# A 31-tap depthwise convolution on TensorE: four taps per matmul, four 32-column strips

### What does this kernel compute?

```python
def causal_dwconv(x, w, b=None):   # y[t] = sum_k w[k] x[t-K+1+k], per channel
    ...
glu = cf_a * jax.nn.sigmoid(cf_b)
c = causal_dwconv(glu, cf_conv_w[l], cf_conv_b[l])   # 31 taps
c = jax.nn.silu(layernorm(c, cf_ln_g[l], cf_ln_b[l]))
y_cf = c @ w_cf_out[l].astype(dt)
```

### Which lines change?

For each chunk of 128 channels and each of its four groups of 32, 16 DMA transfers copy `G` with token shifts 0 to 3 to the four quarters of the partitions. A matmul contracts over 128 partitions, 32 channels times 4 shifts, and writes 32 output channels; four groups write four strips of 32 columns of one PSUM bank, and eight steps of four tokens cover 32 taps, the last with weight zero. The weights of a chunk are made by one VectorE product. The stacked inputs have two buffers, so the transfers for chunk 2 wait for the matmuls of chunk 0, and those for chunk 3 for chunk 1. In the layer norm, one of two temporaries is now overwritten in place. The tap weights are laid out on the host to suit.

```diff
-            G = AR.alloc([4, 1054], BF16)
+            G = AR.alloc([4, 1056], BF16)
...
-            DG31R = Rot("dg31", [31, 128], BF16)
+            DG31R = Rot("dg31", [4, 8, 32], BF16)
+            XSR = Rot("xs", [4, 1052], BF16)
...
+            S.op("dve", lambda e: e.memset(G[:, :, 1054:1056], 0.0), ["ast0", "ast1"], ["gpad"])
+            stacks = []
+
+            def stack_shifts(j):
+                xs, xsr = XSR.get()
+                for s_ in range(4):
+                    for g in range(4):
+                        S.dma("sp", lambda e, s_=s_, g=g: e.dma_start(
+                            out=xs[s_ * 32:(s_ + 1) * 32, g, :], in_=G[g * 32:(g + 1) * 32, j, s_:s_ + 1052]),
+                            "xs" + xsr[-1], reads=["g%dh" % j, "g%d_0" % j, "g%d_1" % j, "gpad"], writes=[xsr])
+                dg, dgr = DG31R.get()
+                wv = PV[:, PV_CFW + j * 32:PV_CFW + (j + 1) * 32]
+                S.op("dve", lambda e: e.tensor_tensor(
+                    out=dg.rearrange("p a b c -> p (a b) c"), in0=wv.unsqueeze(2).to_broadcast([128, 32, 32]),
+                    in1=CST[:, C_IDS:C_IDS + 32].unsqueeze(1).to_broadcast([128, 32, 32]), op=ALU.mult), ["cst", "pv"], [dgr])
+                stacks.append((xs, xsr, dg, dgr))
...
-            dgc = dg31_build(0)
             for j in range(4):
-                dgn = dg31_build(j + 1) if j + 1 < 4 else None
-                dg, dgr = dgc
+                if j == 0:
+                    stack_shifts(0)
+                    stack_shifts(1)
+                elif j < 3:
+                    stack_shifts(j + 1)
+                xs, xsr, dg, dgr = stacks[j]
                 for pt in range(2):
                     p, pr = pf()
-                    MM([(p, dg[:, k, :], G[:, j, pt * 512 + k:pt * 512 + k + 512], k == 0, k == 30) for k in range(31)],
-                       [dgr + "_%d" % k for k in range(31)] + ["g%dh" % j, "g%d_0" % j, "g%d_1" % j], [pr])
+                    MM([(p[g * 32:(g + 1) * 32, :], dg[:, g, r_, :], xs[:, g, pt * 512 + 4 * r_:pt * 512 + 4 * r_ + 512], r_ == 0, r_ == 7)
+                        for r_ in range(8) for g in range(4)], [dgr, xsr], [pr])
...
-                    t2, t2r = t2R_.get()
-                    TT(t2, pn_, t, ALU.add, [pnr, tr], [t2r])
-                    ACT(ACFT[:, j, sl], t2, AF.Silu, [t2r, "pv"], ["acft%d" % pt],
+                    TT(t, pn_, t, ALU.add, [pnr, tr], [tr])
+                    ACT(ACFT[:, j, sl], t, AF.Silu, [tr, "pv"], ["acft%d" % pt],
```

More of the change, by code:

```diff
@@ L19 @@
 ENGS = ("pe", "act", "dve", "pool", "sp")
[L21 to L24, removed]
+PV_MIXPRE, PV_FFNPRE, PV_SCW, PV_CFW, PV_CFB, PV_LNG, PV_LNB, PV_FGW, PV_FVW = 0, 8, 16, 28, 156, 160, 164, 168, 234
+NPV = 300
+C_ID, C_DM, C_XI, C_ZS, C_GC, C_IDS = 0, 128, 640, 896, 1152, 1154
+NCST = 1186
 class Sched:
@@ L220, in prep_pv @@
     cfw = np.asarray(inp["cf_conv_w"][l], np.float32)
-    pv[:, PV_CFW:PV_CFW + 124] = cfw.reshape(31, 4, 128).transpose(2, 1, 0).reshape(128, 124)
+    cfp = np.zeros((32, 512), np.float32)
+    cfp[:31] = cfw
+    pv[:, PV_CFW:PV_CFW + 128] = cfp.reshape(8, 4, 4, 4, 32).transpose(1, 4, 2, 3, 0).reshape(128, 128)
     pv[:, PV_CFB:PV_CFB + 4] = fm(inp["cf_conv_b"][l], 4)
@@ L233, in make_consts @@
     cst[:, C_ID:C_ID + 128] = np.eye(128)
+    cst[:, C_IDS:C_IDS + 32] = np.tile(np.eye(32), (4, 1))
     gam = 1.0 - np.exp2(-5.0 - np.arange(4))
@@ L282, in alloc @@
             ap = ap.bitcast(F32)
+        if len(shape) == 4:
+            return ap.rearrange("p (a b c d) -> p a b c d", a=shape[0], b=shape[1], c=shape[2])
         if len(shape) == 2:
@@ L323, in build @@
     PSB = nc.alloc_psum_tensor("PSB", [128, 2, 1024], BF16)
-    AR = Arena(nc, S, 85 * 1024)
+    AR = Arena(nc, S, 87 * 1024)
     ident_f = CST[:, C_ID:C_ID + 128]
@@ L703, in build @@
                 CP(GH[:, j, :], G[:, j, 1024:1054], ["g%d_1" % j, "g%dh" % j], ["gh%d" % j])
[L704 to L709, removed]
-            dgc = dg31_build(0)
-            for j in range(4):
-                dgn = dg31_build(j + 1) if j + 1 < 4 else None
-                dg, dgr = dgc
+            for j in range(4):
+                if j == 0:
[4 more added lines that the diff above has]
+                xs, xsr, dg, dgr = stacks[j]
                 for pt in range(2):
                     p, pr = pf()
-                    MM([(p, dg[:, k, :], G[:, j, pt * 512 + k:pt * 512 + k + 512], k == 0, k == 30) for k in range(31)],
-                       [dgr + "_%d" % k for k in range(31)] + ["g%dh" % j, "g%d_0" % j, "g%d_1" % j], [pr])
+                    MM([(p[g * 32:(g + 1) * 32, :], dg[:, g, r_, :], xs[:, g, pt * 512 + 4 * r_:pt * 512 + 4 * r_ + 512], r_ == 0, r_ == 7)
+                        for r_ in range(8) for g in range(4)], [dgr, xsr], [pr])
                     bias = PV[:, PV_CFB + j:PV_CFB + j + 1]
@@ L721, in build @@
                     ACT(CSQ[:, j, pt * 512:(pt + 1) * 512], p, AF.Square, [pr, "pv"], ["csq%d_%d" % (j, pt)], bias=bias)
-                dgc = dgn
             rowA = AR.alloc([512], F32)
@@ L727, in build @@
             tR = Rot("lnt", [512], F32)
-            t2R_ = Rot("lnt2", [512], F32)
             for pt in range(2):
```

### What did one profiled run look like?

How to read it: one execution, slowest core, us unless ns; L and a number is a source line. 1 busy time by engine, 2 the same in 40 slices (tenths; PEclk the granted TensorE clock), 3 DMA queues, 4 the chain that set the end, 5 groups by cost and what they waited for, 6 DMA issues and landing times.

```text
span 3394.3 us, 41546 instructions; the slowest of 8 cores (3382.3 to 3394.3 us)
## 1 busy us (share of the span) xinstructions
PE 2760.2 (81%) x12476; PEld 1257.4 (37%) x12724; DVE 1414.1 (42%) x4445; ACT 1030.6 (30%) x1825; POOL 151.2 (4%) x290
## 2 busy tenths in 40 slices
PE   3688796697897979898966879777879796979797
PEld 1333343343343434343432324333324343434343
DVE  3423445424454343434343334553334543434343
ACT  1421322422223232323234132323132332323232
POOL 0000000000001000000000000000000010101010
PEclk9899897798898989898977979888989898989898
DMA  6030333030427552525231204231114292626251
GB/s 177 16 54 13 76 66 70 2 67 1 87 49 125 87 87 50 89 49 94 52 72 21 47 13 92 38 72 35 33 37 81 44 167 58 112 51 106 56 100 44
DMA packets 51274, 219.60 MB, mean 65 GB/s; under 512 B 5104, under 2 KB 5360, under 8 KB 43888
## 3 DMA queue, kind: packets, MB, share of 16 engines
q0 software_dynamic: 41184, 187.71, 31.3%
q1 hardware_dynamic: 9872, 29.21, 2.6%
HBM read 396.21 MB, written 8.39 MB: 119 GB/s over the span
## 4 chain that ended last, share of the span: by engine, by line
PE 71%; DVE 11%; issue 7%; ACT 6%; DMA 3%; DVEq 0%; SPq 0%; ACTq 0%; POOLq 0%
PE PSF L402 70%; ACT arena L384 4%; DVE arena L387 2%; DVE arena L396 2%; DVE arena L391 2%; DMA RING<-wst 1%; PE PSB L406 1%; DVE RS L396 1%; ACT HT L384 1%; DVE arena L411 1%; DMA PVt<-pv 1%; DMA out<-X 1%; DVE SMALL L599 1%; ACT SMALL L410 1%; DVE SMALL L411 0%
## 5 line engine op out<-in xcount | busy, mean ns | idle before, releaser
L402 PE MATMUL PSF<-HT,RING 128*128 128x512 bf16 x6016 | 1418.1, 387 | 72.9 <-ACT arena L384 33.0
L384 ACT ACTIVATE arena<-PSF 128x512 bf16<-128x512 f32 (+2 forms) x1024 | 610.2, 597 | 1533.2 <-PE PSF L402 1236.3
L402 PE MATMUL PSF<-arena 128*128 128x512 bf16 (+2 forms) x3796 | 859.9, 372 | 167.3 <-DVE arena L387 68.8
L402 PEld LDWEIGHTS PSF<-HT,RING 128*128 128x128 bf16 x6144 | 608.3, 99 | 825.9 <-issue 130.3
L387 DVE TENSOR_TENSOR arena<-PSF,arena 128x512 f32<-128x512 f32 (+1 forms) x592 | 403.3, 690 | 679.4 <-PE PSF L402 447.4
L402 PEld LDWEIGHTS PSF<-arena 128*128 128x128 bf16 (+1 forms) x3868 | 368.2, 98 | 614.3 <-issue 189.3
L391 DVE TENSOR_SCALAR arena<-CST,PVt 128x128 bf16<-128x128 f32 x1600 | 330.5, 279 | 68.0 <-PE PSF L402 68.0
L406 PE MATMUL PSB<-IDB,arena 128*128 128x128 bf16 x704 | 94.6, 298 | 300.3 <-DVE arena L391 243.9
L356 POOL DMA_DIRECT2D RING<-wst x264 | 139.5, 529 | 3166.6 <-PE PSF L402 1501.1
L399 DVE COPY FH<-arena 128x2 bf16<-128x2 bf16 x352 | 60.5, 172 | 375.0 <-ACT arena L384 373.8
L402 PE MATMUL PSF<-arena,RING 128*128 128x512 bf16 x752 | 196.0, 380 | 0.8
(11 more groups left out here) (49 smaller groups left out, 845.1 us busy)
## 6 DMA issues: line engine op xcount, KB each, us to landing
RING<-wst POOLq DMA_DIRECT2D x192, 512.0 KB, 5.5
RING<-wst POOLq DMA_DIRECT2D x32, 1152.0 KB, 8.3
RING<-wst POOLq DMA_DIRECT2D x24, 1024.0 KB, 7.9
RING<-wst POOLq DMA_DIRECT2D x16, 768.0 KB, 6.4
arena<-wst POOLq DMA_DIRECT2D x22, 512.0 KB, 9.7
X<-x SPq DMA_DIRECT2D x4, 2048.0 KB, 20.6
arena<-rope SPq DMA_DIRECT2D x16, 512.0 KB, 8.5
out<-X SPq DMA_DIRECT2D x4, 2048.0 KB, 7.0
```

What stands on the lines that cost most here:

```text
L384: S.op("act", lambda e: e.activation(out=out, in_=in_, func=func, **kw), r, w)
L402: S.pe([(lambda e, o=o, a=a, b=b, s0=s0, s1=s1: e.matmul(o, lhsT=a, rhs=b, start=s0, stop=s1)) for (o, a, b, s0, s1) in specs], r, w)
```

### How fast was the old version?

| what | before |
|---|---|
| time, median of 3 runs | 3403.13 us |
| lowest run | 3402.18 us |
| span of the profiled execution, slowest core | 3394.3 us |
| spans of the 8 cores | 3382.3 to 3394.3 us |
| TensorE matmul busy | 2760.2 us, 81% |
| VectorE busy | 1414.1 us, 42% |
| ScalarE busy | 1030.6 us, 30% |
| chain that ended last, TensorE's share | 71% |

### Faster or slower?

The edit saved 3.0% of the run time.

The changed kernel took 3300.47 us (median), against 3402.65 us for the kernel before, run beside it: a ratio of 0.9703 with a 95% interval of 0.9685 to 0.972. It is 3.0% faster, 102 us.

What follows compares the result with a forecast made beforehand. TensorE was taken to set the convolution's length, with transfers limiting each stage's second half after the change. About 37 us saved per stage, four times, 148 us, gave 3255 us, range 3210 to 3335 us.

Steps and rivals of the forecast that it cites:

- The main cause: Convolution stage: matmuls writing four different strips were taken as likely to run side by side, at three to four times.
- The speed of the strips: Convolution matmuls: with overlap of three to four times, a chunk needs about 4.6 us in place of 13.4.
- The mis-sized term: Stacking of convolution inputs: 16 transfers per chunk on one queue, up to 6 us of issue and 3 us of landing.
- The clock after the waits: TensorE in the convolution after each wait: a lower clock, for which little was added, with no figure given.
- The way to no change: Convolution strips run one after another, 55 us; only about 5 us a stage saved; 3395 us; within 2% given 0.11.

### Why was the prediction right in its direction and too large in its size?

**The main cause was named and is shown.** The prediction took the four 32-column strips to run side by side. They do: 32 matmuls of 512 columns take 1.73 us at full clock, against 6.90 us when all of them are sent into one strip with everything else unchanged. That kernel took 3388.8 and 3392.3 us; the changed one takes 3300.5 and the one before 3402.7. So about 90 of the 102 us come from the strips. The rest of the change brings 9 to 12 us: a shorter start of the stage, since one VectorE product replaces 31 diagonals and TensorE idles 3.3 us where it idled 8.1, less what the layer norm loses.

**The speed of the strips was put too low.** The forecast gave a chunk of 128 channels 4.6 us, a factor of about three. At full clock a chunk takes 3.5 us (7.09 us for two), a factor of four. The forecast took three to four from four matmuls of 64 rows and 128 columns that run in 0.29 us together. That row shows less: one of them takes 0.21 us, and at 216 ns for 512 columns the next follows 0.054 us later, so four take about 0.27 us two at a time and 0.37 us one after another. A factor above two was a guess, and it came out well. On the page "TensorE: Matmul & The Clock Gate", section "Measured speedup vs the span model", the Trainium skill gives 2.38 for three column strips; no run here has three, and four strips reach 6.90 / 1.73, 4.0.

**The mis-sized term was the issue of the transfers.** The forecast gave the 16 transfers that stack a chunk's inputs up to 6 us of issue and 3 us of landing, from a larger load that held the queue for 0.37 us. An issue of these took 0.575 us (median), and with four buffers, so that the queue never waited for one, it needed 0.70 us per transfer. For chunk 2 the 16 issues took about 10.9 us, the landing 2.0 us. So chunk 2 came 12.5 us after chunk 0 had freed its buffer (272.1 to 284.57), not 9, and chunk 3 10 us after chunk 2, not 6. The buffer that chunk 3 was to wait for was free when chunk 1's matmuls ended, at 275.4 us; its transfers stood behind those of chunk 2 on the queue until 283 us. With half of the issues of these chunks on GpSimd's queue the kernel took 3249.8 and 3255.2 us, about the 3255 us forecast, and the stage fell from 35.8 to 26.0 us. With four buffers in place of two and one queue it took 3276.7 to 3287.3 us. The queue's issue was thus the larger limit, the late release of the buffers the smaller one. The Trainium skill says on the page "DMA: Bandwidth & Descriptors", section "Rules for kernel authors", that spreading transfers over several engines' queues saves only the issue time of the sequencer. The trace agrees: the issue time was what TensorE waited for, with the DMA engines 45% busy on average.

**The clock after the waits was noticed and sized a little too small.** "I add little for a lower clock": in the first of the four convolution stages the granted clock averaged 0.56 over chunk 2, after a wait of 9.1 us, and 0.55 over chunk 3, and they took 6.4 and 6.5 us where 3.5 was possible. Chunk 2's share of this is hidden, since TensorE then still waited 3.66 us for chunk 3's inputs. Chunk 3's reaches the end of the stage: 1.9 us more than the 4.6 forecast here, 0.4 to 0.7 us more in the other three stages of that core.

Together the stage was forecast to end 37 us earlier and ended 28 us earlier (113 us over four stages), 35 us less over four stages. Most of that is the queue: in that first stage chunk 3 began 29.5 us after the start of TensorE's wait, where the forecast's figures give 23.0 (an end at 294, less 4.6 for the chunk, less the start at 266.4), so 6.5 of about 8 us are its late inputs and 1.9 its slower clock.

**The layer norm was overlooked.** The forecast passed over the temporary that is overwritten in place. It makes VectorE wait for ScalarE one product sooner, 7 us over four stages (38.2 to 38.5 us each in place of 36.5 to 36.8). With the temporary put back the stretch took 36.7 to 37.1 us, so 5 to 6 of the 7 us are shown to come from it.

**The way to no change did not happen in this kernel.** The forecast said that strips run one after another would give 3395 us; forced into one strip, they gave 3388.8 and 3392.3 us.

113 us of stage less 7 us of layer norm is 106 us; the spans of the two profiled executions differ by 96 us, the medians by 102 us. VectorE on the profiled core of the changed kernel waited 42 us for the loads of the rotary tables (for queries and keys) where the one before waited 18. Over the eight cores that wait rose from 24 to 30 us on average, the stages were 110 us shorter, the layer norm 7 us longer and the span 100 us shorter. So about 6 us of the longer wait are common and the rest is that core's; why the loads came later was not taken apart.

### What carries over to other kernels?

When a matmul needs few output columns, groups of outputs can go into strips of the array and run side by side; issue the strips in turn, step by step, since strip by strip here gave only half of the overlap. Look then at what feeds them: small transfers were paid for per issue on their queue here (0.575 us for 65.8 KB, 0.368 us for 512 KB), so count issues as well as bytes, spread them over queues that are idle, and start them early enough that other work covers the wait. A wait of TensorE can cost more than its length: the chunks behind waits of 9.12 and 3.66 us ran at a granted clock of 0.56 and 0.55.

### What did the runs show of the hardware that was not expected?

- TensorE did not start matmuls strictly in the order of the program, though the description of the kernel says that each engine works in that order. Issued strip by strip, eight in a row for each, they still ran two at a time, 3.52 us for 32, and a layer norm matmul started at 303.24 us, ahead of three convolution matmuls that stand before it (303.45, 303.67 and 303.88 us). When all use one strip 32 matmuls take 6.90 us. The Trainium skill's page "TensorE: Matmul & The Clock Gate", section "The mechanism", says that matmuls start and end strictly in order; for starts in different strips these runs show otherwise.
- Four strips with 128 rows each, streaming four different inputs, ran at 54 ns per matmul of 512 columns (1.73 us for 32), with no loss against a quarter of 216 ns.
- A transfer of 32 rows and 65.8 KB held SyncE's queue longer (0.575 us) than one of 512 KB (0.368 us); on GpSimd's queue the same transfers took 0.498 us. Why the smaller transfer takes longer to issue is open.
